# A fused decoder layer on eight cores: two late load slots handed to other units, stick-breaking probabilities one step sooner, split places in another order

## The edit

- Slot 9, two halves of memory of which one is the place of C's rounded softplus, takes the last unit of `xk` and no longer the first of `wo`. Its wait, for C's second sums (`s_tri` 2), comes before that unit now. Slot 4, with the same wait, takes a unit of `wv` (place 41 in the order from `wk` 4 on) and no longer the fourth of `wo` (place 46). The units between shift over the ordinary slots.
- VectorE subtracts C's sums one step sooner and, for the first, ahead of that step's splits; ScalarE's exponential, table load and rounded probabilities, and VectorE's rest of them, come one step sooner.
- The split places of `wo` start with the two of x and the one over the first group's probabilities, and go on with the three of the values. The first two halves of `wo` are split before the second outputs are added, and not after.
- TensorE waits for the outputs of the first 16 steps two heads at a time and not for all.

```diff
--- before.py
+++ after.py
@@ -268,9 +268,9 @@
 
 
 
-        AFTER = {3: 10, 1: 21, 0: 29, 2: 47, 4: 46, 5: 51, 6: 24, 7: 32, 8: 8}
+        AFTER = {3: 10, 1: 21, 0: 29, 2: 47, 4: 41, 5: 51, 6: 24, 7: 32, 8: 8}
         EXTRA_FIRST = {e: UNIT["wk", 4] + later for e, later in AFTER.items()}
-        EXTRA_FIRST.update({9: UNIT["wo", 0], 10: UNIT["wo", 1]})
+        EXTRA_FIRST.update({9: UNIT["xk", NK // 2 - 1], 10: UNIT["wo", 1]})
         START = {u: RAW_RING + e for e, u in EXTRA_FIRST.items()}
         SLOT, BEFORE, held = [], [], []
         for u in range(len(UNITS) + 1):
@@ -439,11 +439,11 @@
             if late < 0:
                 return w_parts[:, wv % WV_RING, :, :], W_ORDER[w - (WV_RING if wv >= WV_RING else SPLIT_RING)]
 
-            place = (w_parts[:, 2, :, :], w_parts[:, 0, :, :], w_parts[:, 1, :, :],
-                     x_parts[:, 0, :, :], x_parts[:, 1, :, :], probs_parts)[late % LATE_RING]
-            if late < WV_RING:
-                return place, W_ORDER[w - WV_RING]
-            return place, W_ORDER[w - LATE_RING] if late >= LATE_RING else ("xk", NK // 2 - 1, 1)
+            place = (x_parts[:, 0, :, :], x_parts[:, 1, :, :], probs_parts,
+                     w_parts[:, 2, :, :], w_parts[:, 0, :, :], w_parts[:, 1, :, :])[late % LATE_RING]
+            if late < LATE_RING - WV_RING:
+                return place, ("xk", NK // 2 - 1, 1)
+            return place, W_ORDER[w - LATE_RING]
 
         probs_parts = all_probs[:, 2 * PASS_COLS:2 * PASS_COLS + 2048].rearrange("p (t c) -> p t c", t=2)
 
@@ -843,10 +843,10 @@
                 if n == 4:
                     act.wait_ge(s_sp, 4)
                     nc.scalar.activation(sp_hi, tc, ACT.Copy).then_inc(s_sph, 1)
-                if n == 11:
+                if n == 10:
                     act.wait_ge(s_ex, 4)
                     nc.scalar.activation(tc, zc, ACT.Exp).then_inc(s_pe, 1)
-                if n == 12:
+                if n == 11:
                     act.wait_ge(s_pe, 1)
                     nc.scalar.preload_act_table(ACT.Sqrt)
                     for b in range(NB):
@@ -859,8 +859,9 @@
                     b_norm_root(0)
                 if n == NK + 8:
                     b_mixed_hi(0)
+            split(2)
             out_halves(1)
-            split(8)
+            split(6)
             act.wait_ge(s_lo, POS["wo", 1, 0] + 1)
             mixed_hi(1)
             split(4)
@@ -951,8 +952,6 @@
                     src = raw_half(half)
                     dve.wait_ge(s_hi, done[0])
                     parts = parts_of(half)[0]
-                    if half == ("wo", 2, 0):
-                        dve.wait_ge(s_lo, POS["wo", 0, 0] + 1)
                     hi, lo = (parts[:, t, :].rearrange("p (f c) -> p f c", f=2) if three_blocks(half) else parts[:, t, :]
                               for t in range(2))
                     nc.vector.tensor_tensor(lo, split_cols(half, src), hi.bitcast(F32), ALU.subtract).then_inc(s_lo, 1)
@@ -1143,6 +1142,12 @@
                 nc.vector.tensor_tensor(own[:, slots, 1, :], by_query(o_b), own[:, slots, 0, :].bitcast(F32),
                                         ALU.subtract).then_inc(s_ml, 1)
 
+            def subtract_c_sums(i):
+
+                dve.wait_ge(s_tri, i + 1)
+                cols = slice(480 * i, 480 * i + 480)
+                nc.vector.tensor_tensor(zc[:, cols], zc[:, cols], bank[2][:, 0:480], ALU.subtract).then_inc(s_exu, 1)
+
             for n in range(WEIGHS):
                 dve.wait_ge(s_yh, n + 1)
                 nc.vector.scalar_tensor_tensor(weighted[:, n % Y_RING, :, 1, :], by_query(bank[Y_BANK[n % Y_RING]][:, :]),
@@ -1150,6 +1155,8 @@
                                                ALU.mult, ALU.subtract).then_inc(s_yl, 1)
                 if n == NK + 1:
                     add_out_halves(0)
+                if n == 8:
+                    subtract_c_sums(0)
                 split(halves_at(n))
 
                 if n == 3:
@@ -1163,17 +1170,13 @@
                 if n == 5:
                     dve.wait_ge(s_sph, 1)
                     nc.vector.tensor_tensor(sp_lo, tc, sp_hi.bitcast(F32), ALU.subtract).then_inc(s_spl, 1)
-                if n in (8, 10):
-                    i = (n - 8) // 2
-                    dve.wait_ge(s_tri, i + 1)
-                    cols = slice(480 * i, 480 * i + 480)
-                    nc.vector.tensor_tensor(zc[:, cols], zc[:, cols], bank[2][:, 0:480], ALU.subtract).then_inc(s_exu, 1)
-                if n == 10:
+                if n == 9:
+                    subtract_c_sums(1)
                     dve.wait_ge(s_exu, 2)
                     for b in range(NB):
                         nc.vector.tensor_tensor(diagonal(zc, b), diagonal(zc, b), over_heads(drop), ALU.add)\
                             .then_inc(s_ex, 1)
-                if n == 13:
+                if n == 12:
                     for b in range(3):
                         dve.wait_ge(s_ph[2], b + 1)
                         nc.vector.scalar_tensor_tensor(probs(p_lo, 1, b, 2, 6), c_cols(tc, b), key_rstd[:, b:b + 1],
@@ -1538,10 +1542,9 @@
                 i, fb = divmod(n, NK)
                 w = ready("wv", n // 2, n % 2)
                 pe.wait_ge(s_yl, n + 1)
-                if n == NK:
-
-                    pe.wait_ge(s_or, 4)
                 for h in range(PASS_HEADS):
+                    if n == NK and h % 2 == 0:
+                        pe.wait_ge(s_or, h // 2 + 1)
                     o = bank[4 + h // 2][:, 256 * (h % 2):256 * (h % 2) + 256].rearrange("p (t c) -> p t c", t=2)
                     last = mm(o, weighted[:, n % Y_RING, h, :, :].rearrange("p t q -> p (t q)"),
                               w[:, :, P * h:P * h + P], fb == 0 and h % 2 == 0)
```

## The program it belongs to

```python
h = rmsnorm(x, g_attn)                        # x (512, 2048) float32
proj = h @ w_in                               # (2048, 6144): q, k, v of 6 A, 4 B and 6 C heads
out_a = dilated_attention(qa, ka, va, table_a)
out_b = diff_attention(qb, kb, vb, table_b, lam, lam_init, g)   # ends in a norm of each head
z = einsum(qc, kc) * scale                    # C: stick-breaking
u = where(mask, log_sigmoid(-z), 0)
r = cumsum(u, reverse=True) - u
out_c = where(mask, exp(log_sigmoid(z) + r), 0) @ vc
x = x + concatenate([out_a, out_b, out_c]) @ w_out              # (2048, 2048)
h = rmsnorm(x, g_mlp)
x = x + square(relu(h @ w_mlp_in)) @ w_mlp_out                  # (2048, 8192), (8192, 2048)
return rmsnorm(x, g_final)
```

## Baseline

| what | before |
| --- | --- |
| time, median of 3 runs | 727.19 us (726.87 to 730.17) |
| profiled execution, its own time | 731.57 us |
| its span, slowest core | 729.7 us (cores 721.9 to 729.7) |
| busy PE, DVE, ACT | 636.4, 574.0, 512.2 us |
| main DMA queue | 225.10 MB, 92.4% of 16 engines' span |
| chain that ended last | PE 35%, DMA 34%, DVE 23%, ACT 5% |

### Its profile

One profiled execution on the slowest core, in us unless ns is written; L12 is line 12 of the kernel. 1 busy time (PEld: TensorE's weight loads), 2 busy tenths in 40 slices (PEclk: granted clock), 3 DMA queues, 4 the chain that ended last, 5 costly groups with the idle time before them and its releaser, 6 DMA issues.

```text
span 729.7 us, 9010 instructions; the slowest of 8 cores (721.9 to 729.7 us)
## 1 busy us (share of the span) xinstructions
PE 636.4 (87%) x3306; PEld 495.0 (68%) x3306; DVE 574.0 (79%) x649; ACT 512.2 (70%) x671; POOL 4.9 (1%) x13
## 2 busy tenths in 40 slices
PE   4799999999999999898779999987877787787785
PEld 1589899999989989765667666654444454554452
DVE  3698844747568888898889999997778777778775
ACT  4687635646586877796679989867667666676664
POOL 0000010000000000000000000000000000000000
PEclk9999999999999999999689999999999999999998
DMA  8999999995995899999999999999999999999981
GB/s 255 339 336 333 331 262 318 332 337 163 318 329 187 238 312 339 341 331 336 346 329 343 338 337 337 336 338 332 338 337 344 343 338 338 327 345 344 338 279 35
DMA packets 33114, 227.69 MB, mean 312 GB/s; under 512 B 3776, under 2 KB 3904, under 8 KB 6256
## 3 DMA queue, kind: packets, MB, share of 16 engines
q1 hardware_dynamic: 32080, 225.10, 92.4%
q10 hardware_dynamic: 992, 2.03, 1.4%
HBM read 226.53 MB, written 0.58 MB: 311 GB/s over the span
## 4 chain that ended last, share of the span: by engine, by line
PE 35%; DMA 34%; DVE 23%; ACT 5%; issue 2%; ACTq 0%; SPq 0%; DVEq 0%
PE bank L1303 35%; DVE w_parts_and_own L958 10%; DMA queries_and_late_slots<-w_down 10%; DMA raw<-w_up 10%; DVE x_parts L958 6%; DMA work<-w_down 5%; DMA raw<-w_down 5%; DMA in_place_of_parts_or_own<-w_down 4%; DVE softplus_and_probs L958 3%; ACT w_parts_and_own L636 2%; DMA work<-x_own_t 1%; ACT x_parts L636 1%; DVE carried_ring L1148 1%; PE bank L1411 0%; DVE hidden L1257 0%
## 5 line engine op out<-in xcount | busy, mean ns | idle before, releaser
L958 DVE TENSOR_TENSOR w_parts_and_own<-raw,w_parts_and_own 128x1024 fp32r<-128x1024 f32 x125 | 150.2, 1221 | 33.4 <-ACT w_parts_and_own L636 33.0
L1303 PE MATMUL bank<-w_parts_and_own 128*128 128x512 f32 x452 | 135.1, 436 | 28.0 <-DVE w_parts_and_own L958 27.7
L636 ACT ACTIVATE w_parts_and_own<-raw 128x1024 fp32r<-128x1024 f32 x125 | 128.5, 1053 | 42.6 <-DMA raw<-w_up 17.5
L1303 PEld LDWEIGHTS bank<-w_parts_and_own 128*128 128x128 f32 x452 | 84.4, 202 | 70.3 <-DVE w_parts_and_own L958 50.8
L958 DVE TENSOR_TENSOR x_parts<-raw,x_parts 128x1024 fp32r<-128x1024 f32 (+1 forms) x90 | 102.2, 1143 | 15.6 <-ACT x_parts L636 14.7
L636 ACT ACTIVATE x_parts<-raw 128x1024 fp32r<-128x1024 f32 (+1 forms) x90 | 88.4, 989 | 10.0 <-DMA raw<-w_up 5.5
L1303 PE MATMUL bank<-w_parts_and_own,hidden 128*128 128x512 f32 x252 | 74.9, 429 | 21.1 <-DVE w_parts_and_own L958 16.5
L958 DVE TENSOR_TENSOR w_parts_and_own<-work,w_parts_and_own 128x1024 fp32r<-128x1024 f32 x66 | 78.7, 1220 | 11.7 <-ACT w_parts_and_own L636 11.4
L1303 PE MATMUL bank<-carried_ring,x_parts 128*128 128x384 f32 (+4 forms) x480 | 80.4, 314 | 1.6 <-DVE carried_ring L963 1.5
L636 ACT ACTIVATE w_parts_and_own<-work 128x1024 fp32r<-128x1024 f32 x66 | 66.9, 1051 | 15.4 <-DMA work<-w_down 7.8
L1303 PEld LDWEIGHTS bank<-carried_ring,x_parts 128*128 128x128 f32 x480 | 73.6, 189 | 5.4 <-issue 1.6
(11 more groups left out here) (193 smaller groups left out, 830.8 us busy)
## 6 DMA issues: line engine op xcount, KB each, us to landing
raw<-w_up SPq DMA_DIRECT2D x34, 1024.0 KB, 33.2
raw<-w_down SPq DMA_DIRECT2D x34, 1024.0 KB, 32.7
work<-w_up SPq DMA_DIRECT2D x17, 1024.0 KB, 24.1
work<-w_down SPq DMA_DIRECT2D x16, 1024.0 KB, 33.7
raw<-wqac SPq DMA_DIRECT2D x12, 1024.0 KB, 21.0
raw<-wk SPq DMA_DIRECT2D x10, 1024.0 KB, 21.4
raw<-wv SPq DMA_DIRECT2D x9, 1024.0 KB, 11.4
queries_and_late_slots<-w_up SPq DMA_DIRECT2D x9, 1024.0 KB, 17.8
```

The costliest lines, as they stand in the source:

```text
L636: nc.scalar.activation(hi if three_blocks(half) else parts[:, 0, :], src, ACT.Copy)\
L958: nc.vector.tensor_tensor(lo, split_cols(half, src), hi.bitcast(F32), ALU.subtract).then_inc(s_lo, 1)
L1303: return nc.tensor.matmul(o, a, b, start=start, stop=True, skip_group_check=True)
```

## A guess before measuring

The prediction took the DMA engines to limit from 250 us to the end, so time is won only where they stand still. Its terms, 3.1 + 1 = 4.1 us gained, gave 723.1 us, range 719.5 to 726.5.

## Timing with the edit

About level: a run takes 0.43% less time than it did.

The changed kernel takes 724.92 us (median of 18 runs) where the kernel before takes 727.98 us beside it: a ratio of 0.9957, 95% interval 0.9947 to 0.9968, or 3.1 us. That is 0.43%, clear of noise, and inside the band of 0.5%. Measured again beside a later experiment the ratio was 0.9961 (0.9946 to 0.9976). The profiled execution took 723.35 us, and its cores' spans are 719.5 to 721.0 us. Every time in this document is the median of all runs, of which a few took some per cent longer, while every ratio, its interval and the microseconds gained come from the others alone.

What follows compares the result with a forecast made beforehand.

Steps and rivals of the forecast that it cites:

- the band of 0.5%: Whole kernel: the outcome class of a time within 0.5% of the kernel before, given a chance of 0.37.
- the first 1.0 us too small: Hole at 230 to 240 us: the last unit of x goes 5 us sooner, its transfer filling 3.1 us.
- the second 0.8 us too large: At 238 to 239 us: four units issued instead of two, less a possible gap before 252.77 us, together 1 us.
- From 250 us on the DMA engines limit: From 250 us to the end DMA limits, 99% busy in the MLP at 336 GB/s; only their idle time wins.
- The last unit of x can go at 233.3 us: Hole at 230 to 240 us: issued 5 us sooner than 238.34 us, its 3.1 us of transfer filling the hole.
- Four units go at 238 to 239 us instead of two: Behind the hole: more units can be issued, removing the short gap before the next unit's issue at 249.35 us.
- a gap opens before 252 us: Before the unit at 252.77 us, which keeps its own wait: a gap of one or two us may open.
- the queue runs dry near 287 us: Near 287 us in the issuing queue: part of the gain may be given back; no size or chance of its own.
- The sooner computation, 1 to 2 us: Probabilities, outputs and W_out splits come sooner, bringing TensorE 1 to 2 us forward; nothing added to the sum.
- the first half: Of the sooner computation: TensorE coming 1 to 2 us forward keeps slots coming for the stream.
- The second half: Of the sooner computation: TensorE coming 1 to 2 us forward does not itself move a DMA-limited end.
- The table load and the probabilities may hold up the weighing: About 3 us of ScalarE, in a step without TensorE slack, delay weighing and later slots: 730 us; slower 0.07.

Runs made afterwards that it cites:

- a later experiment: Slot 10 handed one unit further, from the second to the third unit of W_out, against the changed kernel; 724.55 us, ratio 0.9962 to the kernel before.

## Looking back

### Why the prediction was right, and which of its terms were not

The outcome: 3.1 us faster (ratio 0.9957, 0.9947 to 0.9968), where 4.1 us were forecast. The predicted 723.1 us, with a range of 719.5 to 726.5 us, holds the 724.92 us measured. The likeliest class did not come true: 0.56 was put on a gain of over 0.5%, and it is 0.43%. That the number is so near owes something to luck, since three of its terms were off in both directions: the first 1.0 us too small, the second 0.8 us too large, and a loss of 1.3 us missing.

The main cause: the stream of weights limits the kernel, and the change lets two units of it (the last of x and one of the values), 1 MB each, be issued at 233 and 234 us, in a hole in which the stream waited for a slot until 238.34 us. From 220 to 240 us 4.56 MB move where 3.18 did, 4.1 us of transfer. Of that, 1.3 us are given back from 300 us on, in a second hole, because there VectorE's splitting of W_out frees the slots and that had come forward by less than the stream: on core 5 nothing is issued between 300.25 and 306.12 us, in which VectorE is never idle. 4.1 + 0.2 - 0.1 - 1.3 = 2.9 us of transfer, and 3.1 us of time (the transfer by one profiled execution of each kernel, the time by many runs). With the two slots alone the hole at 220 to 240 us was filled as well, but the second hole was deeper (6.02 MB from 300 to 320 us against 6.33 with the whole change and 6.72 before), and the kernel gained only 1.1 us (0.9985, 0.9968 to 1.0001). With all but the slots it gained 1.0 us (0.9987, 0.9971 to 1.0004). So neither part alone gives the whole. Whether they give more together than the two apart, 2.1 us in sum, the intervals do not tell.

Point by point:

- From 250 us on the DMA engines limit, and time is won only where they stand still: right. The bytes gained by 360 us are 2.9 us of transfer, and the time moved by 3.1 us. In the MLP the changed kernel streams at 338.6 GB/s, the one before at 338.0.
- The last unit of x can go at 233.3 us, since its new slot waits only for the last cumulative sum of C, the stick-breaking heads: right, it went at 233.15 us. The term of 3.1 us for it was too small. Slot 4 has the same wait and serves the unit directly behind, which was counted with those at 238 us; it went at 234.00 us. Two units fell into the hole, and the term measured 4.1 us.
- Four units go at 238 to 239 us instead of two, and a gap opens before 252 us, together worth 1 us: too large. Three went then, for the reason just given. The next had to wait until 251.84 us, its own wait as forecast, and the gap before it took nearly all: from 250 to 255 us 283 GB/s became 212, by the mean of the cores. From 240 to 260 us together 278.9 GB/s became 282.8, and the term measured 0.2 us.
- Part of the gain may be given back where the queue runs dry near 287 us: this was named as a possibility, with nothing in the sum, and that is the step that failed. The queue ran dry at 300 us, not 287, and it costs 1.3 us. Before, the stream was far enough behind its own queue to run through the 8.6 us in which nothing was issued (300.13 to 308.75 us), and 347 GB/s show no hole there. The wait was in the old trace; what was missing was to ask whether a stream that is 4 us ahead would still be covered by it.
- The sooner computation, 1 to 2 us, keeps slots coming but does not itself move the end: the first half is borne out by the run with the slots alone, where two of the three microseconds are missing. It came forward by more than forecast, 3.1 us at the first square of the new x (341.2 against 344.3 us). The second half is nearly right: all but the slots gave 1.0 us as the best estimate, and its interval (0.9971 to 1.0004) holds no gain at all as well as 2.1 us.
- The table load and the probabilities may hold up the weighing, and the time is 730 us: this did not happen. C's probabilities ended at 247.31 us, as forecast (247.5). VectorE waits 2.32 us for ScalarE one step sooner than it had waited 2.01 us, and TensorE is busy all of 220 to 250 us.

The run in which another hole was filled bears the main cause out: with slot 10 moved one unit later, 2.0 us more of transfer took place between 240 and 260 us, and the time did not move (0.9962, beside 0.9961 for the whole change on the same chip, each to 0.0015). This lead was lost mostly before the second hole, at 285 to 300 us, behind a wait of 9.5 us of the queue for TensorE, which had to weigh with an earlier unit of x before a slot came free. So with a longer lead the place near 287 us that the prediction had named does become a hole, and after this change more lead alone is worth nothing that these runs can measure.

The Trainium skill, in "Perfetto Trace Analysis", section "Optimization Strategy", advises to look for the gaps on the engine that limits, to find the semaphore that each waits for and to make that dependency end sooner. The gap at 230 us agrees: it was a wait for a slot, and the other slot was free 5 us sooner. The gap at 300 us shows the limit of one pass of it, since it exists only once the first is closed.

What stays open: whether the two parts give more together than apart, and how the sooner computation divides. With C's sums and probabilities left late the rest of the change gave 2.6 us (0.9942 to 0.9987), with the old split places and order 2.5 us (0.9948 to 0.9985). Neither can be told from the whole, nor from the other. TensorE's wait by two heads at a time was not tried alone.

### What to carry to other kernels

When a stream limits and a hole in it is a wait for memory, price the filled hole, then follow the queue on to the next stretch in which nothing is issued, and ask whether the stream, now that much further ahead, still has work queued through it. What frees memory there is computation, so a lead that runs ahead of that computation is given back. Keep such a ledger in bytes by window, not in busy shares.

### What the runs showed of the hardware

The DMA engines' busy share and their bytes part company: core 5 of the kernel before shows a share of 0.96 with 264 GB/s from 250 to 260 us, and 0.99 with 337 GB/s in the MLP. What makes them slow in that window was not tried; two units whose slots lie in two pieces were issued there, which is not shown to be the reason.

A lower granted clock of TensorE cost one core nothing while the stream limited it. On core 5 of the changed kernel it was 0.82 from 360 to 500 us, against 0.97 before:

```profile
360.00:500.00 140.00, 134.44 (x521) 102.86 (x520) 132.53 (x128) 120.01 (x136) 0.00 (x0) 0.82 0.99 340
```

TensorE's busy time there rose from 129.28 to 134.44 us of 140, the stream kept 340 GB/s, and this core's span was 720.2 us, in the middle of the others.
